# An expert's two products set apart, and their halves formed once per group of experts

**Trace summary.** One profiled execution on the slowest core, in us unless ns is written; L12 is line 12 of the kernel. 1 busy time (PEld: TensorE's weight loads), 2 busy tenths in 40 slices (PEclk: granted clock), 3 DMA queues, 4 the chain that ended last, 5 costly groups with the idle time before them and its releaser, 6 DMA issues.

```text
span 1004.9 us, 24205 instructions
## 1 busy us (share of the span) xinstructions
PE 963.4 (96%) x9862; PEld 749.8 (75%) x9862; DVE 830.5 (83%) x1508; ACT 674.1 (67%) x1116; POOL 0.7 (0%) x10
## 2 busy tenths in 40 slices
PE   9999999999998999999999999999999989999994
PEld 7877777777776799866578777777777768998652
DVE  6796767876789899998888876678768889999986
ACT  7665555876365898886677545567743669988864
POOL 0000000000000000000000000000000000000000
PEclk9999999999999999999999999999999999999998
DMA  9855444333563399998736534542345425999961
GB/s 366 328 171 156 145 140 136 120 105 120 159 233 121 112 347 365 358 368 301 271 108 228 177 125 135 153 143 92 106 149 167 151 66 201 371 362 366 375 211 56
DMA packets 59655, 205.05 MB, mean 204 GB/s; under 512 B 7216, under 2 KB 10348, under 8 KB 59020
## 3 DMA queue, kind: packets, MB, share of 16 engines
q1 hardware_dynamic: 56748, 198.08, 56.8%
q10 hardware_dynamic: 2784, 5.28, 1.5%
HBM read 198.76 MB, written 3.40 MB: 201 GB/s over the span
## 4 chain that ended last, share of the span: by engine, by line
PE 58%; DVE 25%; DVEq 7%; ACT 5%; issue 4%; DMA 1%; SPq 0%; ACTq 0%
PE bank L1865 36%; DVE wlo L1127 13%; PE bank L1889 4%; DVEq L1788 4%; PE bank L2410 3%; ACT whi L591 3%; DVE xT L1140 2%; PE bank L1894 1%; PE bank L2227 1%; DVE mo L1790 1%; DVE xlo L1146 1%; PE bank L2426 1%; PE bank L1934 1%; DVEq L1178 1%; PE bank L2159 1%
## 5 line engine op out<-in xcount | busy, mean ns | idle before, releaser
L1127 DVE SCALAR_TENSOR_TENSOR wlo<-w,whi 128x1024 f16<-128x1024 f32 x358 | 429.3, 1220 | 61.4 <-ACT whi L591 59.8
L591 ACT ACTIVATE whi<-w 128x1024 f16<-128x1024 f32 x358 | 368.9, 1049 | 77.6 <-PE bank L1865 47.3
L1865 PE MATMUL bank<-xhi,whi 128*128 128x320 f16 x688 | 206.1, 300 | 0.7 <-DVE wlo L1127 0.7
L1865 PE MATMUL bank<-xlo,whi 128*128 128x320 f16 x688 | 205.7, 299 | 0.0
L1865 PE MATMUL bank<-xhi,wlo 128*128 128x320 f16 x688 | 205.7, 299 | 0.0
L1865 PE MATMUL bank<-arena_b,whi 128*128 128x112 f16 x2048 | 161.7, 213 | 7.9 <-DVE wlo L1127 6.8
L1865 PEld LDWEIGHTS bank<-arena_b,whi 128*128 128x128 f16 x2048 | 149.6, 98 | 13.0 <-issue 9.1
L1865 PE MATMUL bank<-arena_b,wlo 128*128 128x112 f16 x1024 | 157.4, 213 | 0.0
L1865 PEld LDWEIGHTS bank<-arena_b,wlo 128*128 128x128 f16 x1024 | 100.1, 98 | 0.0
L1865 PEld LDWEIGHTS bank<-xhi,whi 128*128 128x128 f16 x688 | 67.2, 98 | 28.4 <-DVE wlo L1127 1.0
L1865 PEld LDWEIGHTS bank<-xhi,wlo 128*128 128x128 f16 x688 | 67.3, 98 | 26.2
(11 more groups left out here) (377 smaller groups left out, 1763.9 us busy)
## 6 DMA issues: line engine op xcount, KB each, us to landing
w<-in_w SPq DMA_DIRECT2D x358, 512.0 KB, 5.1
arena_b<-head_rows ACTq DMA_DIRECT2D x2, 1920.0 KB, 10.1
rows<-in_rows SPq DMA_DIRECT2D x2, 1024.0 KB, 10.0
xT<-in_x SPq DMA_DIRECT2D x2, 640.0 KB, 5.7
out_y<-xT SPq DMA_DIRECT2D x4, 320.0 KB
out_ckv<-arena_a SPq DMA_DIRECT2D x2, 320.0 KB
acc<-kr SPq DMA_DIRECT2D x2, 288.0 KB
arena_c<-kr SPq DMA_DIRECT2D x2, 288.0 KB
```

The source lines that it names most:

```text
L591: A(whi[:, n % SLOTS, :], w32[:, n % RAW, :], ACT.Copy, scale=WS).then_inc(hi_done.sem, 1)
L1127: V.scalar_tensor_tensor(wlo[:, n % SLOTS, :], w32[:, n % RAW, :], WS, whi[:, n % SLOTS, :], ALU.mult, ALU.subtract).then_inc(lo_done.sem, 1)
L1865: ins = M(out, w[:, s, sub * P:(sub + 1) * P], rhs(part, k), start=(n == 0), stop=(n == 3 * len(subs) - 1))
```

**Starting point.**

| what | us |
|---|---|
| median of three runs | 1006.89 |
| lowest, highest run | 1006.74, 1007.63 |
| span of the profiled execution | 1004.9 |
| TensorE busy in the span | 963.4 |
| VectorE busy | 830.5 |
| ScalarE busy | 674.1 |

**Computes.**

```python
gsel = jnp.argmax(gscore, axis=-1)                  # one group of 4 experts per token
_, idx = lax.top_k(jnp.where(emask, sb, -jnp.inf), TOP_K)   # 2 experts inside it
out = _swiglu(xf, sg, su, sd).astype(jnp.float32)   # shared expert
for e in range(N_EXPERTS):                          # 16 experts of width 256
    out = out + gate[:, e:e + 1] * _swiglu(xf, wg[e], wu[e], wd[e])

def _swiglu(x, wg, wu, wd):
    return (jax.nn.silu(x @ wg) * (x @ wu)) @ wd
```

**Patch.**

- A new tile `h_grp` (896 columns of float32 in the place of `br_hi`, which is not in use during the experts) collects the second products of a group's four experts.
- ScalarE no longer makes the high half of each expert's product. `products_hi(g)` makes that of a whole group (128 x 896) in one instruction; it stands in the first expert of the next group, behind the second weight half (`hi_e(2)`), and for the last group behind the loop.
- VectorE no longer makes the low half of each product. `products_lo(g)` makes that of a group; it stands in the first expert of the next group, behind `lo_e(3)`, and for the last group behind the loop.
- VectorE's drain goes. The second product stands behind `lo_e(4)`, and waits on the signal of the first; the first waits on the signal of the expert's second product before.
- `e_hi` and `e_lo` count groups instead of experts, and `group_down(g)` waits for `g + 1` of them.

```diff
+GW2 = 2 * PER_GROUP * CAP
...
+        h_grp = br_hi[:, :].bitcast(F32)[:, 0:2 * PER_GROUP * CAP]
...
+                    def products_hi(g):
+
+                        act.wait_ge(e_prod.sem, e_prod.value(l, PER_GROUP * (g + 1)))
+                        A(hhi[:, H0 + g * GW2:H0 + (g + 1) * GW2], h_grp, ACT.Copy, scale=UN * XS / GS
+                          ).then_inc(e_hi.sem, 1)
...
                                     hi_e(2)
+                                    if e and e % PER_GROUP == 0:
+                                        products_hi(e // PER_GROUP - 1)
...
                                     hi_e(4)
                                     if e < KD:
                                         acc_start(e)
-                                    act.wait_ge(e_prod.sem, e_prod.value(l, e + 1))
-                                    A(hhi[:, bass.ds(e * (2 * CAP) + H0, 2 * CAP)], h2[:, 0:2 * CAP],
-                                      ACT.Copy, scale=UN * XS / GS).then_inc(e_hi.sem, 1)
+                    products_hi(GROUPS - 1)
...
+                    def products_lo(g):
+
+                        dve.wait_ge(e_hi.sem, e_hi.value(l, g + 1))
+                        V.scalar_tensor_tensor(hlo[:, H0 + g * GW2:H0 + (g + 1) * GW2], h_grp, UN * XS / GS,
+                                               hhi[:, H0 + g * GW2:H0 + (g + 1) * GW2], ALU.mult,
+                                               ALU.subtract).then_inc(e_lo.sem, 1)
...
                             if e < EXPERTS - 1:
                                 lo_e(3)
-
+                            if e and e % PER_GROUP == 0:
+                                products_lo(e // PER_GROUP - 1)
+
+                            dve.wait_ge(e_prod.sem, e_prod.value(l, e))
                             dve.wait_ge(e_silu.sem, e_silu.value(l, e + 1))
                             dve.wait_ge(blk_done.sem, blk_done.value(l, g0 + 4))
                             V.tensor_tensor(h1[:, 0:W2], ht[:, 0:W2], bank[UPB[2 * e2 + 1]][:, 0:W2],
                                             ALU.mult).then_inc(e_free.sem, 1)
-                            dve.drain()
-                            dve.wait_ge(gb_ps.sem, gb_ps.value(l, e + 1))
-                            V.tensor_tensor(two(h2[:, 0:W2]), two(h1[:, 0:W2]),
-                                            bank[4 + 2 * e2][:, 0:CAP].unsqueeze(1).broadcast_to(
-                                                [P, 2, CAP]), ALU.mult).then_inc(e_prod.sem, 1)
                             if e == EXPERTS - 1:
                                 lo_e(3)
                             lo_e(4)
-                            dve.wait_ge(e_hi.sem, e_hi.value(l, e + 1))
-                            V.scalar_tensor_tensor(hlo[:, bass.ds(e * W2 + H0, W2)], h2[:, 0:W2],
-                                                   UN * XS / GS,
-                                                   hhi[:, bass.ds(e * W2 + H0, W2)], ALU.mult,
-                                                   ALU.subtract).then_inc(e_lo.sem, 1)
+                            dve.wait_ge(e_free.sem, e_free.value(l, e + 1))
+                            dve.wait_ge(gb_ps.sem, gb_ps.value(l, e + 1))
+                            V.tensor_tensor(two(h_grp[:, e % PER_GROUP * W2:(e % PER_GROUP + 1) * W2]),
+                                            two(h1[:, 0:W2]),
+                                            bank[4 + 2 * e2][:, 0:CAP].unsqueeze(1).broadcast_to(
+                                                [P, 2, CAP]), ALU.mult).then_inc(e_prod.sem, 1)
+                    products_lo(GROUPS - 1)
...
-                        pe.wait_ge(e_lo.sem, e_lo.value(l, 4 * (g + 1)))
+                        pe.wait_ge(e_lo.sem, e_lo.value(l, g + 1))
```

More of the change, by code:

```diff
@@ L382, in build_trunk @@
         e_prod = sig("e_prod", EXPERTS, 2)
-        e_hi = sig("e_hi", EXPERTS)
-        e_lo = sig("e_lo", EXPERTS)
+        e_hi = sig("e_hi", GROUPS)
+        e_lo = sig("e_lo", GROUPS)
         sums = sig("sums", 8)
@@ L1080, in _ @@
                     for s_, n in ((xg_ev, 4 * GROUPS), (ot_ev, GROUPS), (yg_hi, 2 * GROUPS), (e_silu, EXPERTS),
-                                  (e_hi, EXPERTS)):
+                                  (e_hi, GROUPS)):
                         act.sem_inc(s_.sem, n)
@@ L1827, in _ @@
                     dve.sem_inc(yg_lo.sem, 2 * GROUPS)
-                    for s_ in (e_free, e_prod, e_lo):
-                        dve.sem_inc(s_.sem, EXPERTS)
+                    for s_, n in ((e_free, EXPERTS), (e_prod, EXPERTS), (e_lo, GROUPS)):
+                        dve.sem_inc(s_.sem, n)
                     shared_lo()
```

**Estimate beforehand.** Four resources stood near full in the experts' stage, with TensorE becoming the floor in groups 0 to 2 and VectorE staying it in group 3. Per layer -3.8 - 1.6 + 0.4 + 0.6 = -4.4, twice: 1006.9 - 8.8 = 998.1 us, range 994.5 to 1004.5.

**After the run.** Faster: a run takes 0.92% less time than it did.

The kernel after takes 997.63 us (median of four runs, 997.11 to 998.19), beside 1006.82 for the kernel before, run with it (1006.61 to 1007.63): a ratio of 0.9908, 95% interval 0.9896 to 0.992. The forecast was 998.1, in a range of 994.5 to 1004.5. The span of the profiled execution went from 1004.9 to 996.3; of the four runs after, the profiled one is the slowest (998.19), so the spans differ by 8.6 where the medians differ by 9.2.

A forecast was written before the change was run, and what follows sets the result against it.

The forecast's parts named there:

- The floors: Experts' gate and up stage: VectorE 5.14 an expert, 21.6 a group; TensorE 5.41 and 21.8, the floor in groups 0 to 2.
- the forecast 14.3: Experts 12 to 15, VectorE's floor: two of 5.14 and one of 4.01, 14.3 against 15.89, so -1.6 a layer.
- The rhythm: First products in a group's middle were to stand 5.4 to 5.5 apart instead of 5.68, and 5.1 to 5.2 in group 3.
- ScalarE's 11.3 us of waits become lead: ScalarE, 15 waits over the 85 us: freed from VectorE's product, it runs ahead as far as TensorE's finished blocks allow.
- VectorE's two short waits at a border: Group borders: VectorE's waits for ScalarE's high half, 0.20 and 0.29 a group, should go.
- the three borders of a layer: Experts 0 to 12: 0.7 added a layer for conversions in one piece while TensorE has little lead, bounds 0 and 2.1.
- The second rival: First expert of groups 1 to 3: conversions in one piece starve TensorE, kernel slower at 1009.9; chance 0.08.
- the half microsecond that was to be its sign: Group borders: TensorE idle over half a microsecond at each, VectorE waiting for a high half behind the group's conversion.
- The loads: Weight loads in the experts' stage: 0.6 a layer allowed for late ones, bounds 0 and all of the gain.
- The first rival: Weight stream limits: unchanged 1006.9 (chance 0.09, shared with the engines' ring); half the gain lost, 1002.5 (chance 0.19).
- The end of the stage: Behind expert 15: first product to next weight 5.0 instead of 3.70, but TensorE paces; cost 0.4 a layer, bounds 0 and 1.3.
- The drain: VectorE, between an expert's two products: removing it returns 0.18 an expert, bounds 0.08 and 0.18.

The follow-up runs named there:

- lessgather: Kernel after, leaving out two of three token tiles in the gathers for groups 1 to 3 (only its time is of use): 994.23 us, ratio 0.9871.
- single: Kernel after, but each expert's product halves are formed by themselves, one expert later, instead of collected per group: 996.64 us, ratio 0.9899.
- hybrid: Kernel after, with groups 0 to 2 converted per expert one expert later, last group collected and converted in two parts: 994.97 us, ratio 0.988.
- border: Kernel after, with ScalarE's slot matrix moved to a group's second expert and no residual part in a group's last expert: 997.28 us, ratio 0.9903.
- tail: Kernel after, with the last group's conversion split in two parts, three experts and then one: 996.52 us, ratio 0.9897.
- adjacent: Kernel after, with an expert's two products together again and a drain between them, halves still one per group: 998.8 us, ratio 0.9919.
- apart_only: Kernel before, with the products set apart and the drain gone, but each product's halves still formed within the expert: 1034.95 us, ratio 1.0279.

**Why the prediction was right.**

**The floors.** VectorE's 5.14 for an expert came out to the digit, inside every group, and its 21.6 a group shows where TensorE has room (lessgather: groups of 21.6). TensorE's 21.8 shows in its own row: 5.41 from expert to expert, 5.55 with the slot matrix, 21.78 a group in single and hybrid, and inside the groups of the kernel after too. Single's first products, 21.76 a group, don't show it by themselves, since VectorE's list is as long there. That TensorE becomes the floor in groups 0 to 2 and VectorE stays it in group 3 is what the runs with fewer gathers showed, and experts 12 to 15 took the forecast 14.3.

**The rhythm was wrong, its mean nearly right.** The prediction wanted 5.4 to 5.5 between first products in groups 0 to 2, as if VectorE followed TensorE at every expert. TensorE does keep 5.41, but VectorE's first products stand mostly 5.14 apart and then 6.7: within a group VectorE runs ahead of TensorE, by 0.27 an expert, and gives it back at the border. The prediction's reason, that ScalarE's 11.3 us of waits become lead, failed: ScalarE has no gap at the border, and when it gets one (border) it spends it waiting for TensorE's blocks. So VectorE's two short waits at a border did not go, as forecast, but became one of 0.47; they went in single, whose conversion is short. For the three borders of a layer the sum held 0.7; against single, which loses nothing at them, they cost 1.2 and 1.6 by VectorE's row (66.47 and 66.86 against 65.27, where 66.2 was forecast), and 0.65 and 1.1 by TensorE's (63.03 and 63.48 against 62.38). In layer 2, 0.4 of it is a longer wait for a high half between experts 2 and 3 (5.76, 5.37 in layer 1); tail, whose code is the same up to there, shows 5.29 and 5.32, so this belongs to the execution, and its cause is open.

**The second rival was at work, in small.** Its mechanism, a piece of work in a row that starves TensorE with no slack to make it good, is what the borders cost. It didn't decide: its bound was a hole of 1.7 in VectorE's row, which was 1.5 (0.47 and 1.0), and TensorE lost 0.3 at two borders of each layer, less than the half microsecond that was to be its sign. Behind the third border TensorE did lose more (6.25 between experts 13 and 14, where 5.14 follows), but there VectorE is the limit anyway.

**The loads: 0 in place of 0.6.** The first rival fell. The stream ran at 381 GB/s, and no load came late, at 6.2 us from issue to landing, within the 8 that the prediction had counted. The Trainium skill (HBM Reference, "Specifications (TRN2)") gives about 358 GB/s as a core's share and says that a core streaming alone measures well above it; the second half is what the trace agrees with, with its 381 here and 405 in the earlier trace rows.

**The end of the stage: 1.2 and 0.7 in place of 0.4.** The 5.0 from first product to next weight half came out (4.97); what failed is what was to follow from it, "TensorE sets the pace there", with 0.1 to 0.3 to spare. Since VectorE has come 0.54 nearer to TensorE, this weight half starts 9.84 behind expert 15's gate rows, 0.73 later than before (9.11). From it to the last down product 48.29 pass, where 48.90 passed before: 0.61 of slack, more than was forecast, which covers all but 0.1. With the slack gone VectorE sets the pace: in tail the weight half starts 9.21 behind the gate rows, the 48.30 stay, and 0.62 a layer comes back. So counted by VectorE's row the end cost 0.66 in each layer; the other 0.53 of layer 1 lies behind the last down product, in code that no run changed and that took between 352.07 and 353.20 in them.

Term by term, by VectorE's row as in the forecast, layer 1 and layer 2: experts 0 to 12 -4.0 and -3.1 (-3.8), experts 12 to 15 -1.6 and -1.6 (-1.6), the end +1.2 and +0.7 (+0.4), late loads 0 and 0 (+0.6). That is -4.4 and -4.1, where -4.4 was forecast. The terms were off in opposite directions, so the close total is in part luck: the loads' 0.6 a layer, which no run shows, made up for borders and ends that cost more than was allowed.

**The drain.** The step took 0.18 from the overlap of two neighbours in the rows before, against a rule of the Trainium skill. The Trainium skill (VectorE: DVE Perf Modes, "The DRAIN you can't avoid") says that the next operation doesn't start before the pipe is empty, and adds that one which isn't held starts earlier; the prediction took up only the first half. The rows decided rightly: two products with the drain between them start 0.47 apart, a product and what follows it without a drain 0.30, and with TensorE relieved the edit that brings the drain back costs 4.2 us. With full gathers it costs 1.2. Both are net of the end of the stage, which gets shorter with it.

**What to carry to other kernels.**

Where two engines have nearly equal lists, an engine's saved time can show first as a lead inside a repeating unit and be given back at the unit's end; count a whole unit, borders included, and compare it with the other engine's whole unit. Take the spacings from the rows of both engines: by VectorE's alone the end of the stage looked like 1.2 and 0.7 us, where TensorE lost 0.1. A few short pieces spread evenly can then beat one longer piece that is cheaper in sum: four low halves of 0.30 beat one of 1.0 plus its wait in three groups of four. And when a wait names an engine (0.47 for ScalarE), take work from the engine behind it and see whether the wait moves: here less work for ScalarE left it at 0.39, and less work for TensorE removed it at five borders of six. It also goes when VectorE gets no lead to give back (5.44 an expert in single, 5.32 in layer 2 of adjacent).

**What was not expected of the hardware.**

- A product's low half of 224 columns takes 0.36 of VectorE's row in the kernel before (876.02 to 876.38 in the earlier trace rows) but 0.31 in single (372.23 to 372.54), with nearly the same duration (0.38 and 0.37): what follows it is a weight half there and the first product here. How much of an instruction is hidden under its neighbour depends on the neighbour, by 0.05 us.
- Setting two dependent instructions apart, which also made the drain needless, cost 28 us (apart_only): a wait of 0.46 on one engine was doubled by the second engine, whose later instructions the first one needs.
- The share of busy time says little near the top: TensorE is 96% busy in the span before and after, and in the stage between 62.40 and 64.89 of 65 us; the count of matmuls in the same stretch (1234, 1314, 1321) follows the times.
